# Six buffers for x, and one sine spread over heads by VectorE, at the start of a decoder block

**Profiler page.** How to read it: one execution, slowest core, us unless ns; L and a number is a source line. 1 busy time by engine, 2 the same in 40 slices (tenths; PEclk the granted TensorE clock), 3 DMA queues, 4 the chain that set the end, 5 groups by cost and what they waited for, 6 DMA issues and landing times.

```text
span 763.3 us, 12032 instructions; the slowest of 8 cores (758.6 to 763.3 us)
## 1 busy us (share of the span) xinstructions
PE 715.3 (94%) x3704; PEld 343.6 (45%) x3704; DVE 385.4 (50%) x624; ACT 440.8 (58%) x784; POOL 60.7 (8%) x153
## 2 busy tenths in 40 slices
PE   4889988989989999999998999899999999999996
PEld 2534444444444444433334555344444444444442
DVE  5767654664355132366655988523222333233676
ACT  6587578788888798666665777532222111111544
POOL 4212010000000000000001333210000000000000
PEclk9999999999999999999999999999999999999999
DMA  6977081000000000600053554789210200000686
GB/s 157 235 195 119 8 131 21 1 15 1 1 15 1 1 1 0 104 8 0 1 90 63 78 79 86 112 175 196 47 41 3 52 1 1 0 1 1 210 311 252
DMA packets 37759, 53.71 MB, mean 70 GB/s; under 512 B 27569, under 2 KB 28081, under 8 KB 35650
## 3 DMA queue, kind: packets, MB, share of 16 engines
q1 hardware_dynamic: 34386, 33.48, 16.5%
q0 software_dynamic: 3312, 19.47, 15.2%
HBM read 56.28 MB, written 8.39 MB: 85 GB/s over the span
## 4 chain that ended last, share of the span: by engine, by line
PE 74%; issue 7%; ACT 7%; DMA 6%; DVE 5%; POOL 1%; SPq 0%; DVEq 0%; ACTq 0%; POOLq 0%
PE psum L989 14%; PE psum L915 7%; PE psum L999 7%; PE psum L984 7%; PE psum L931 7%; PE psum L885 6%; PE psum L903 5%; PE psum L818 5%; DMA arena<-x 4%; PE psum L978 4%; PE psum L922 2%; DMA arena<-arena 2%; ACT arena L1101 2%; PE psum L781 2%; PE psum L796 1%
## 5 line engine op out<-in xcount | busy, mean ns | idle before, releaser
L1101 ACT ACTIVATE arena<-psum 128x1024 bf16<-128x1024 f32 (+1 forms) x160 | 146.1, 935 | 30.3 <-PE psum L885 16.1
L1195 ACT ACTIVATE arena<-psum 128x512 f32<-128x512 f32 x64 | 38.2, 597 | 155.3 <-PE psum L989 155.3
L989 PE MATMUL psum<-arena 128*128 128x512 bf16 x512 | 120.9, 379 | 0.0
L885 PE MATMUL psum<-arena 96*128 96x512 bf16 (+1 forms) x320 | 89.1, 347 | 2.4 <-ACT arena L1101 2.0
L931 PE MATMUL psum<-arena 128*128 128x512 bf16 x384 | 89.8, 383 | 1.3 <-ACT arena L1157 1.3
L903 PE MATMUL psum<-arena 128*128 128x512 bf16 (+1 forms) x320 | 84.7, 346 | 5.5 <-DVE arena L1383 5.5
L989 PEld LDWEIGHTS psum<-arena 128*128 128x128 bf16 x512 | 50.0, 98 | 60.7 <-issue 0.5
L818 PE MATMUL psum<-arena 128*128 128x512 bf16 x256 | 74.0, 378 | 0.5 <-ACT arena L1020 0.2
L984 PE MATMUL psum<-arena 128*128 128x512 bf16 x256 | 60.5, 379 | 0.0
L915 PE MATMUL psum<-arena 128*128 128x512 bf16 x256 | 58.2, 380 | 0.4 <-DVE arena L1320 0.4
L1488 DVE SCALAR_TENSOR_TENSOR arena<-arena,psum 128x512 bf16<-128x512 f32 x32 | 22.0, 688 | 70.8 <-ACT arena L1195 70.8
(11 more groups left out here) (149 smaller groups left out, 1003.4 us busy)
## 6 DMA issues: line engine op xcount, KB each, us to landing
arena<-x SPq DMA_DIRECT2D x32, 512.0 KB, 6.0
arena<-w_blocks POOLq DMA_DIRECT2D x16, 1024.0 KB, 10.9
out<-arena SPq DMA_DIRECT2D x15, 512.0 KB, 3.8
arena<-w_cq POOLq DMA_DIRECT2D x3, 256.0 KB, 11.9
arena<-arena SPq DMA_DIRECT2D x12, 64.0 KB, 2.3
arena<-w_uq POOLq DMA_DIRECT2D x1, 576.0 KB, 8.0
arena<-w_ckv POOLq DMA_DIRECT2D x1, 512.0 KB, 18.1
arena<-w_ukv POOLq DMA_DIRECT2D x1, 512.0 KB, 12.9
```

The lines of the kernel that those rows point to most:

```text
L885: mm = engine.matmul(bank(b + m)[:, n0:512], lhsT=Kall[0:96, i, kt * 128:(kt + 1) * 128], rhs=Qall[0:96, i, c * 512 + n0:(c + 1) * 512], s ...
L989: mm = engine.matmul(bank(b), lhsT=wg[:, kc, cols], rhs=hT[:, kc, sl], start=(kc == 0), stop=(kc == 7))
L1101: engine.activation(out=PT[u % NPT][:, :, n0:512], in_=bank2(b)[:, :, n0:512], func=AF.Exp, scale=SCALE).then_inc(B.drained[b], 1)
L1195: engine.activation(out=yt[n % 2], in_=bank(b), func=AF.Tanh, scale=0.5).then_inc(B.drained[b], 1)
```

**Starting point.**

| engine | busy us | share of the span |
|---|---|---|
| PE (TensorE matmul) | 715.3 | 94% |
| ACT (ScalarE) | 440.8 | 58% |
| DVE (VectorE) | 385.4 | 50% |
| POOL (GpSimd) | 60.7 | 8% |

**Computes.**

```python
h = rmsnorm(x, g_in[l])                       # x: (8, 2048, 1024) float32
proj = h @ w_in[l]
(c_q, c_kv, k_r, z_mla, q_g, k_g, v_g, a_lr, z_gla, gate_mla, gate_gla) = jnp.split(proj, split_points, axis=-1)
ang = positions.astype(jnp.float32)[..., None] * freqs      # 16 frequencies
cos, sin = jnp.cos(ang)[:, :, None, :], jnp.sin(ang)[:, :, None, :]
q = (rmsnorm(c_q, g_q[l]) @ w_uq[l]).reshape(B, S, 8, 96)
q = concatenate([q[..., :64], apply_rope(q[..., 64:], cos, sin)])
kv = (rmsnorm(c_kv, g_kv[l]) @ w_ukv[l]).reshape(B, S, 8, 128)
k_rope = apply_rope(k_r[:, :, None, :], cos, sin)
...                                           # attention, gated linear attention, merge, final rmsnorm
```

**Change tried.** There are six buffers for x instead of four; the two new ones lie in weight slot 2, so the loads of `qg` and `kg` now wait until tile 11 has been normalised. ScalarE computes the sine once, of 128x512, and VectorE spreads it over the heads in four copies, one in each of slots 0 to 3. The turning of the tables and the copies behind it come one slot later. The first weight loads are issued one tile sooner in GpSimd's order.

```diff
+NXS = 6
 def tensor(s):
-            return [("rtr", s - 1, 0), ("rtr", s - 1, 1)] if s > 0 else []
+            return [("rtr", s - 2, 0), ("rtr", s - 2, 1)] if s > 1 else []
...
-            return group(("sm", c)) + (... if c else [("rtr", 3, 0), ("rtr", 3, 1)]) + lat(c, 0, 0, 4)
+            return group(("sm", c)) + (... if c else [("rtr", 2, 0), ("rtr", 2, 1)]) + lat(c, 0, 0, 4)
...
-            return lat(c, 0, 4, 8) + lat(c, 1, 0, 4) + mine + lat(c, 1, 4, 8)
+            return lat(c, 0, 4, 8) + lat(c, 1, 0, 4) + mine + lat(c, 1, 4, 8) + ([] if c else [("rtr", 3, 0), ("rtr", 3, 1)])
...
-    out = [("xs", 0), ("xn", 0), ("xs", 1), ("xn", 1), ("xt", 0), ("sin", 0), ("xs", 2)]
+    out = [("xs", 0), ("xn", 0), ("xs", 1), ("xn", 1), ("xt", 0), ("xs", 2), ("sin",)]
-        act = ([("xc", s)] if s < NT else []) + ([("sin", 1)] if s == 0 else [])
+        act = [("xc", s)] if s < NT else []
...
-        if s < 5:
+        if s < 4:
+            out.append(("rep", s // 2, s % 2))
+        if s < 6:
             out += [("rtc",) + g[1:] for g in pe if g[0] == "rtr"]
...
-    xs = [at(o_qg + 4096 * i, F32, D) for i in range(NXB)]
+    xs = [at(o_qg + 4096 * i, F32, D) for i in range(4)] + [slots[2].bitcast(F32)[:, D * i:D * (i + 1)] for i in range(2)]
...
-        for t in range(1, NXB):
+        for t in range(1, NXS):
             load_x(t)
-        for t in range(NXB, NT):
-            e.wait_ge(v_xn, t - NXB + 1)
+        for t in range(NXS, NT):
+            e.wait_ge(v_xn, t - NXS + 1)
             load_x(t)
...
-            if st == ("xs", 2):
+            if st == ("xs", 1):
                 engine.dma_start(out=slots[1][:, 2048:3072], in_=wsm_d).then_inc(d_sm, 16)
...
             elif st == ("xs", 14):
+                e.wait_ge(v_xn, 12)
                 load_slot("qg")
                 load_slot("kg")
...
             if st[0] == "rtr":
-                e.wait_ge(a_sin, 2 * (g // 2) + idx + 1)
+                e.wait_ge(v_rep, 2 * (g // 2) + idx + 1)
...
             elif st[0] == "sin":
                 e.wait_ge(v_ang, 11)
-                half = st[1]
-                for idx in range(2):
-                    src = r3(ang[1][...], 8).unsqueeze(2).to_broadcast([128, 8, 8, 16])
-                    dst = rep[idx][:, half * 1024:(half + 1) * 1024].rearrange("p (t h f) -> p t h f", t=8, h=8)
-                    engine.activation(out=dst, in_=src, func=AF.Sin).then_inc(a_sin, 1)
+                engine.activation(out=ang[2], in_=ang[1], func=AF.Sin).then_inc(a_sin, 1)
...
+            elif st[0] == "rep":
+                _, half, idx = st
+                e.wait_ge(a_sin, 1)
+                src = r3(ang[2][:, idx * 256 + half * 128:idx * 256 + half * 128 + 128], 8).unsqueeze(2).to_broadcast([128, 8, 8, 16])
+                CP(out=rep[idx][:, half * 1024:(half + 1) * 1024].rearrange("p (t h f) -> p t h f", t=8, h=8), in_=src).then_inc(v_rep, 1)
```

More of the change, by code:

```diff
@@ L122, in tensor @@
         if i == 0:
-            return group(("sm", c)) + ([("ones", c - 1, 3), ("ones", c - 1, 4)] if c else [("rtr", 3, 0), ("rtr", 3, 1)]) + lat(c, 0, 0, 4)
+            return group(("sm", c)) + ([("ones", c - 1, 3), ("ones", c - 1, 4)] if c else [("rtr", 2, 0), ("rtr", 2, 1)]) + lat(c, 0, 0, 4)
         first = {9: ("q", 0, 0), 10: ("X1", 0), 11: ("X2", 0), 13: ("k", 0, 0), 14: ("v", 0, 0), 15: ("X1", 1),
@@ L516, in build_program @@
     g_const, v_const, g_vones, g_gcon = sem("g_const"), sem("v_const"), sem("g_vones"), sem("g_gcon")
-    d_xs = [sem(f"d_xs{i}") for i in range(NXB)]
+    d_xs = [sem(f"d_xs{i}") for i in range(NXS)]
     d_gin, d_pos, d_small = sem("d_gin"), sem("d_pos"), sem("d_small")
     a_xss, g_xms, g_xrs, v_xn = sem("a_xss"), sem("g_xms"), sem("g_xrs"), sem("v_xn")
-    v_ang, a_sin = sem("v_ang"), sem("a_sin")
+    v_ang, a_sin, v_rep = sem("v_ang"), sem("a_sin"), sem("v_rep")
     a_sq, p_ones, a_lln, a_lrs = sem("a_sq"), sem("p_ones"), sem("a_lln"), sem("a_lrs")
@@ L564, in load_x @@
         def load_x(t):
-            engine.dma_start(out=xs[t % NXB], in_=x_d[t * 128:(t + 1) * 128, :]).then_inc(d_xs[t % NXB], 16)
+            engine.dma_start(out=xs[t % NXS], in_=x_d[t * 128:(t + 1) * 128, :]).then_inc(d_xs[t % NXS], 16)
         engine.dma_start(out=posi, in_=pos_d).then_inc(d_pos, 16)
@@ L1041, in act_program @@
                 t = st[1]
-                e.wait_ge(d_xs[t % NXB], 16 * (t // NXB + 1))
+                e.wait_ge(d_xs[t % NXS], 16 * (t // NXS + 1))
                 e.wait_ge(a_xss, t)
-                engine.activation(out=junk, in_=xs[t % NXB], func=AF.Square, accum_out=st0[:, 3 * t:3 * t + 1]).then_inc(a_xss, 1)
+                engine.activation(out=junk, in_=xs[t % NXS], func=AF.Square, accum_out=st0[:, 3 * t:3 * t + 1]).then_inc(a_xss, 1)
             elif st[0] == "sin":
                 e.wait_ge(v_ang, 11)
-                half = st[1]
-                for idx in range(2):
-                    src = r3(ang[1][:, idx * 256 + half * 128:idx * 256 + half * 128 + 128], 8).unsqueeze(2).to_broadcast([128, 8, 8, 16])
-                    dst = rep[idx][:, half * 1024:(half + 1) * 1024].rearrange("p (t h f) -> p t h f", t=8, h=8)
-                    engine.activation(out=dst, in_=src, func=AF.Sin).then_inc(a_sin, 1)
+                engine.activation(out=ang[2], in_=ang[1], func=AF.Sin).then_inc(a_sin, 1)
             elif st[0] == "xc":
@@ L1334, in dve_program @@
                     filled(("xt", t - 2))
-                STT(out=xn[t % 2], in0=xs[t % NXB], scalar=rs, in1=gin_bc, op0=ALU.mult, op1=ALU.mult).then_inc(v_xn, 1)
+                STT(out=xn[t % 2], in0=xs[t % NXS], scalar=rs, in1=gin_bc, op0=ALU.mult, op1=ALU.mult).then_inc(v_xn, 1)
             elif st[0] == "nlat":
```

**Predicted.** Data was taken to bound the kernel until about 50 us, then TensorE. Holes give 4.8 us, plus up to 2 from stops, less about 2 for contending loads: about 5 us saved, 760.5 us, between 757 and 764.5.

**After the run.** Faster: a run takes 0.54% less time than it did.

The changed kernel takes 762.02 us (median of 5 runs, 761.32 to 763.82) against 765.55 us in the same runs; the ratio is 0.9946, with a 95% interval of 0.9934 to 0.9957. It is faster by 3.5 us. One run of the kernel before took 887.4 us, in a slow state of the chip, and is not in the ratio.

A forecast was written before the change was run, and what follows sets the result against it.

The forecast's parts named there:

- The front is limited by data, and a shift of it moves the end: Until about 50 us the changed stretch waits for data; the rest, limited by TensorE, moves with it, about 5 us sooner.
- the holes in the DMA, 4.8 us: Three stretches of 3 us between 6 and 51 us, with DMA shares 0.58, 0.29 and 0.53, together 4.8 us to win.
- The two loads asked for at the start fill the first two holes and so earn 3.4 us: Tiles 4 and 5 queue behind the first four at about 4 us; with weights about 2 us sooner, this fills 3.4 us.
- ScalarE freed of the sines asks for later tiles sooner: Four 1.0 us spreads become one 0.6 us sine; tiles 2 and 3 squared 2 to 3 us sooner, their buffers re-requested sooner.
- The weights asked for sooner help to fill the hole: Weights are asked for about 2 us sooner, which with tiles 4 and 5 fills the first two DMA holes, 3.4 us.
- The third hole: The DMA stretch of 3 us with share 0.53, which the change was said to fill probably, beyond the first two's 3.4 us.
- VectorE's copies of about 1 us, with nothing on the path: VectorE takes four copies of about 1 us in slots where it waited for squares; nothing put on the path for them.
- Up to 2 us from fewer stops, less about 2 us for loads that contend: TensorE, with data sooner, loses some later stops, gaining up to 2 us; contending loads cost about 2 us.

**Why the prediction was right, and where it was not.**

The main cause is the two extra buffers for x. Six buffers alone, with the sines and the weight loads left as they were, bring 766.04 us to 760.90 us; the changed kernel without them, with the new sine and the earlier weights only, takes 767.79 us, 1.8 us more than the kernel before. The forecast was 760.5 us, 5 us saved; the changed kernel took 762.02 us, 3.5 us saved. Below, the end of the front is the start of the first matmul of the first `qg` group, and a hole is a stretch in which the DMA engines were partly idle.

- **The front is limited by data, and a shift of it moves the end: right.** ScalarE stood idle for x for 6.0 to 9.8 us on each core before, and for 2.0 us or less on six of eight cores after. The end of the front came 4.1 us sooner on the median core and the kernel 3.5 us. Over seven kernels the two differences agree within 0.7 us.
- **The gain is about the holes in the DMA, 4.8 us: near in size, in part by luck.** On the core that the forecast read, DMA shares of 0.58, 0.29 and 0.53 in three stretches of 3 us, from 9, 12 and 36 us on, became 0.90, 0.90 and 1.03 on the slowest core after. But on the median of the eight cores these three stretches held 2.8 us before, not 4.8. Over all stretches from 6 to 45 us the holes came to 3.8 us on the median core before, 0.6 us in the changed kernel and 0.5 us with the buffers alone; the front ended 4.1 and 5.5 us sooner. What gave the rest is not shown. TensorE's clock may be part of it: between 20 and 40 us it was below full on every core before, on none in the changed kernel and on two with the buffers alone. It is not the main cause, since with four buffers, the new sine and the earlier weights it was 1.00 on every core and the front still ended 2.2 us later than before.
- **The two loads asked for at the start fill the first two holes and so earn 3.4 us: right only with the depth behind them, a condition that the forecast did not name.** Depth is how many tiles ahead the later loads are asked for: six, before four. This is the step that was incomplete. With six loads at the start and a depth of four afterwards the kernel took 766.59 us beside 765.96: the first holes were closed (0.95 and 0.95), but the DMA fell to 0.51 and 0.78 between 30 and 36 us. A hole that was closed early opened again later, when the next load had to wait for a tile whose work waited for data. With a depth of six but no earlier start it took 764.52 us, 1.4 us gained; the early start adds about 3.7 us to that. The third hole was 1.4 us on the core that the forecast read, but 0.4 us on the median core, so that the depth's gain has the same size shows nothing. Only both together kept enough loads of x asked for, before and behind the weights.
- **ScalarE freed of the sines asks for later tiles sooner: true and without worth.** It squared tile 3 at 13.71 us instead of 16.69. But with six buffers and the old sines the kernel took 760.88 us, no slower than with the new one.
- **The weights asked for sooner help to fill the hole: wrong.** With them at the old step it took 761.02 us. In one profiled execution of each, two or three cores waited over 3 us for x in both six-buffer kernels with earlier weights, and no core over 0.9 us in both with the old step. On core 4 of the changed kernel the wait for tile 10 stopped TensorE for 3.70 us, and its front ended at 91.5 us, where the median core's ended before. Whether this costs the slowest core time, or chance put those stops there, stays open: the ratios of 0.9946 (changed kernel), 0.9943 (weights at the old step), 0.9938 (old sines) and 0.9938 (buffers alone) lie inside each other's intervals.
- **VectorE's copies of about 1 us, with nothing on the path: over-sized, and on the path after all.** They took 0.69 us each, and on six of eight cores two of them stand on the chain of waits, 1.3 us together. With the buffers alone ScalarE's old sines stand there on six cores, 2.4 to 2.8 us together, so the change put one cost in the place of another; what that is worth in time is inside the noise. The Trainium skill (VectorE: DVE Perf Modes, The perf-mode tier table) has a float32 copy in SBUF of 2048 elements at 1227 ns; half of that would be 0.61 us for 1024, an estimate from that page. The trace's 0.69 us is 0.08 us above it.
- **Up to 2 us from fewer stops, less about 2 us for loads that contend: neither was measured by itself.** The two terms cancel in the sum, so nothing here tests their sizes. Loads of x did get longer, at the median from 8.0 to 11.6 us from issue to landing on the slowest cores. With the buffers alone they took 9.9 to 10.7 us, and that kernel gained 5.1 us, so a longer load is not in itself a loss. The Trainium skill (DMA: Bandwidth & Descriptors, Issuing engines are not separate DMA queues) says that transfers started by different engines run on the same 16 DMA engines and interleave. The trace agrees: in the kernel before, a tile of x asked for at 14.52 us, behind two of the three w_cq loads on another engine's queue, landed after 10.1 us, ahead of the second of them (asked for at 14.26 us, landed after 11.9 us). The tile asked for just ahead of the weights took 5.2 us.

**What to carry to other kernels.**

Where loads in flight are limited by buffers that a later stage frees, look at which requests stand in the queue when a burst of other loads enters it: here one asked for behind the burst took 10.1 us and one ahead of it 5.2 us, and in an in-order engine everything behind the late tile waits too. Filling one visible hole of the DMA was worth nothing here while the depth behind it stayed short, and about 3.7 us with it, so test the start and the depth apart as well as together. A part of a change that frees an engine in a stretch limited by data should be priced at zero until a run with that part alone says otherwise.

**What was not expected.**

- Earlier weight loads and the freed ScalarE together made the four-buffer kernel slower, 767.79 us against 766.04: tile 4 went behind the weights and ScalarE waited 4.04 us for it.
- The earlier weight loads also hold up VectorE. GpSimd issues all five before the statistics of tile 1: in the changed kernel's slowest core the last is issued at 12.25 us, the statistics follow at 12.89 us, and VectorE stands 2.38 us before it normalises tile 1. On the median core that step starts at 14.4 to 14.6 us in the three kernels with earlier weights, and at 12.1 to 12.8 us in the five with the old step. The load of x that waits for tile 1 is asked for later with it.
- TensorE's granted clock was lower after some of its waits for data, which adds to their price: after a stop of 3.70 us two stretches show 0.65 and 0.78, and ten matmuls took 3.78 us instead of 2.32, 1.5 us more. In the kernel before, every core's clock was below full in at least one of the stretches from 20 to 30 and from 30 to 40 us (0.71 to 0.97); in the changed kernel it was 1.00 on all eight cores in both. It did not fall after every stop: with four buffers, the new sine and the earlier weights the longest stop of each core was 1.7 to 2.9 us, and each showed 1.00 in every stretch from 20 to 60 us.
